# A top-k limit search that changes from bits to halved float steps after nine rounds

## The diff under test

The search loop becomes two loops. The first does nine rounds as before, which fixes sign and exponent. Then a float step is derived from the limit's exponent. Each of 22 further rounds, and one last move after them, adds or subtracts: the count's comparison gives 1 or 0, the move multiplies this and a constant by the step, adds the limit, and the instruction's accumulator output is the new limit; the step is then halved. All the new short operations have an accumulator output, also those whose sum nobody reads. Seven counts per round stay. The counts that ran in the old loop's last half turn, whose result was not used, are gone.

```diff
@@ -687,6 +687,14 @@
 def sel_memory(sb, m):
     m.sel_i = sb("selection_bits", [P, 6, NB - 1], I32)
     m.sel_n = sb("selection_counts", [P, 3, NB - 1])
+    m.sel_s = sb("selection_steps", [P, NB - 1])
+    m.sel_p = sb("selection_sides", [P, NB - 1, 2])
+    m.sel_a = sb("selection_sums", [P, 2, 1])
+    m.sel_w = sb("selection_moves", [P, 2, 2])
+
+
+EXPONENT_ROUNDS = 9
+MANTISSA_ROUNDS = 23
 
 
 def best_keys(nc, dve, steps, m, groups, k, work):
@@ -698,6 +706,7 @@
     part = lambda x, g: x[:, first[g]:first[g] + n[g]]
     found, cand, flip, bit, top, reach = (m.sel_i[:, q, :] for q in range(6))
     count, more, need = (m.sel_n[:, q, :] for q in range(3))
+    step, side = m.sel_s[:], m.sel_p[:]
     limit = flip.bitcast(F32)
     last = {}
     at = [0]
@@ -705,8 +714,14 @@
     def need_step(x):
         dve.wait_ge(steps.sem, at[0] + x)
 
+    def in_turn(g, ops):
+
+        def run(op):
+            need_step(last[g])
+            last[g] = steps.issued(op())
+        return [lambda op=op: run(op) for op in ops]
+
     def short_steps(g, update):
-
 
         f, c, fl, b, t, r, cn = (part(x, g) for x in (found, cand, flip, bit, top, reach, count))
         ops = []
@@ -719,11 +734,22 @@
                 lambda: V.tensor_scalar(fl, c, 31, -1, ALU.arith_shift_right, ALU.bitwise_xor),
                 lambda: V.tensor_tensor(fl, fl, t, ALU.bitwise_or),
                 lambda: V.tensor_tensor(fl, fl, c, ALU.bitwise_xor)]
-
-        def run(q, op):
-            need_step(last[g])
-            last[g] = steps.issued(op())
-        return [lambda q=q, op=op: run(q, op) for q, op in enumerate(ops)]
+        return in_turn(g, ops)
+
+    def half_steps(g):
+
+
+        cn, sd, st = (part(x, g) for x in (count, side, step))
+        unused = m.sel_a[:, g, 0:1]
+
+        def move(q):
+            t = first[g] + q
+            return V.tensor_scalar(m.sel_w[:, g, :], side[:, t, :], step[:, t:t + 1], limit[:, t:t + 1],
+                                   ALU.mult, ALU.add, accum_out=limit[:, t:t + 1])
+        ops = [lambda: V.tensor_scalar(sd[:, :, 0], cn, float(k), 0.0, ALU.is_ge, ALU.add, accum_out=unused)]
+        ops += [lambda q=q: move(q) for q in range(n[g])]
+        ops += [lambda: V.tensor_scalar(st, st, 0.5, 0.0, ALU.mult, ALU.add, accum_out=unused)]
+        return in_turn(g, ops)
 
     def counts(g, out, op, need_first):
         def run(q):
@@ -743,9 +769,26 @@
             for y in short[q * per:(q + 1) * per]:
                 y()
 
+    def rounds(number, per_turn, shorts):
+
+        start = steps.n
+        with dve.Fori(0, number) as r:
+            at[0] = per_turn * r
+            last[1] = start
+            side_by_side(counts(0, count, ALU.is_ge, [start]), shorts(1))
+            last[0] = last["counts"][-1]
+            side_by_side(counts(1, count, ALU.is_ge, [last[1]]), shorts(0))
+        assert steps.n - start == per_turn
+        steps.n += (number - 1) * per_turn
+        at[0] = 0
+
     steps.done(V.memset(found, 0), V.memset(bit, 1), V.memset(m.sel_n[:], 0.0))
     steps.done(V.tensor_scalar(bit, bit, 31, None, ALU.logical_shift_left))
     steps.done(V.tensor_copy(top, bit))
+    for q, t in enumerate(tiles):
+        if t.shape[0] < P:
+            steps.done(V.tensor_copy(found[:, q:q + 1], top[:, q:q + 1]))
+            steps.done(V.memset(found[:t.shape[0], q:q + 1], 0))
     for g in range(2):
         last[g] = steps.n
         for x in short_steps(g, False):
@@ -753,17 +796,20 @@
     need_step(steps.n)
     for x in counts(1, count, ALU.is_ge, [steps.n]):
         x()
-    per_turn = len(tiles) + 2 * 8
-    start = steps.n
-    with dve.Fori(0, 32) as r:
-        at[0] = per_turn * r
-        last[1] = start
-        side_by_side(counts(0, count, ALU.is_ge, [start]), short_steps(1, True))
-        last[0] = last["counts"][-1]
-        side_by_side(counts(1, count, ALU.is_ge, [last[1]]), short_steps(0, True))
-    assert steps.n - start == per_turn
-    steps.n += 31 * per_turn
-    at[0] = 0
+    rounds(EXPONENT_ROUNDS, len(tiles) + 2 * 8, lambda g: short_steps(g, True))
+    need_step(steps.n)
+    steps.done(V.tensor_scalar(step.bitcast(I32), flip, 0x7f800000, None, ALU.bitwise_and))
+    steps.done(V.tensor_scalar(step, step, 2.0 ** -126, 0.5, ALU.max, ALU.mult))
+    steps.done(V.memset(side[:, :, 1], -0.5))
+    rounds(MANTISSA_ROUNDS - 1, 2 * len(tiles) + 4, half_steps)
+    need_step(steps.n)
+    for x in counts(0, count, ALU.is_ge, [steps.n]):
+        x()
+    steps.done(V.memset(side[:, :, 1], -1.0))
+    for g in range(2):
+        last[g] = steps.n
+        for x in half_steps(g)[:-1]:
+            x()
     need_step(steps.n)
     for g in range(2):
         for x in counts(g, more, ALU.is_gt, [steps.n]):
```

## The computation

```python
def index_scores(q_idx, w_idx, k_idx):
    dots = jnp.einsum('bthd,bsd->bths', q_idx, k_idx).astype(jnp.float32)
    w = w_idx.astype(jnp.float32) * (IDX_HEADS * IDX_DIM) ** -0.5
    return jnp.einsum('bths,bth->bts', jax.nn.relu(dots), w)

def select_keys(scores, q_pos, n_keys, k_top):
    k_pos = jnp.arange(n_keys)
    causal = k_pos[None, None, :] <= q_pos[None, :, None]
    _, idx = lax.top_k(jnp.where(causal, scores, NEG_BIG), k_top)
    valid = idx <= q_pos[None, :, None]
    return idx, valid

def layer(l, x, attend, x0_re, x0_im):
    x = x + 0.5 * swiglu(rmsnorm(x, g_ffn1[l]), w1_gate[l], w1_up[l], w1_down[l])
    h = rmsnorm(x, g_mix[l])
    q, k, v, qi, ki, wi, u, gates = jnp.split(h @ w_in[l], PROJ_SPLITS, axis=-1)
    ...
    o_a = attend(l, q, k, v, qi, ki, wi).reshape(b, t, D_ATTN)
    y_s, xr, xi = s5_scan(u, x0_re, x0_im, a_re[l], a_im[l], log_dt[l], b_re[l], b_im[l],
                          c_re[l], c_im[l], d_skip[l])
    ...
```

## Baseline

| | before |
|---|---|
| device time, median of 3 runs (range) | 3091.74 us (3087.39 to 3092.32) |
| profiled execution: own time, span | 3075.62 us, 3073.8 us |
| busy in the span: TensorE, VectorE, ScalarE, GpSimd | 2596.8, 1276.9, 626.8, 888.8 us |
| counts (L733) on 128-row score tiles: first and last start | 1022.7 us, 1375.0 us |
| counts (L733): 128-row tiles, shortest and longest | 600 ns, 1282 ns |
| the read of the accumulator behind each of them, median | 82 ns |
| projection matmuls (L577), last start | 1363.3 us |
| last item of the mask in the chain of waits (VectorE, L782): start, length | 1410.32 us, 1.29 us |
| next item in that chain (a transfer of the sample rows): start | 1412.81 us |
| GpSimd's subtraction for a unit's weights (L553), 35 of them, mean | 2366 ns |

### Profiler output for the unedited kernel

How to read it: one execution, slowest core, us unless ns; L and a number is a source line. 1 busy time by engine, 2 the same in 40 slices (tenths; PEclk the granted TensorE clock), 3 DMA queues, 4 the chain that set the end, 5 groups by cost and what they waited for, 6 DMA issues and landing times.

```text
span 3073.8 us, 40875 instructions
## 1 busy us (share of the span) xinstructions
PE 2596.8 (84%) x16047; PEld 2424.6 (79%) x16047; DVE 1276.9 (42%) x2746; ACT 626.8 (20%) x1099; POOL 888.8 (29%) x549
## 2 busy tenths in 40 slices
PE   5999999999859899972827558588879999999996
PEld 4999999999847899971612446388769999999995
DVE  2222232222337899996723352233342222222224
ACT  4211111110133323311612110411131111111103
POOL 2522223322141111213970150032153323222210
PEclk9999999999979999986967555799989999999998
DMA  3211111210121222212224210151011211111101
GB/s 97 63 48 42 42 41 48 61 41 27 47 74 56 69 83 86 87 60 115 106 109 165 40 16 0 66 195 49 28 55 52 60 42 48 49 42 42 42 15 56
DMA packets 182779, 189.25 MB, mean 62 GB/s; under 512 B 18524, under 2 KB 164176, under 8 KB 179784
## 3 DMA queue, kind: packets, MB, share of 16 engines
q1 hardware_dynamic: 162584, 133.18, 14.4%
q0 software_dynamic: 2944, 35.65, 3.1%
q10 hardware_dynamic: 17120, 18.52, 1.7%
HBM read 160.10 MB, written 25.78 MB: 60 GB/s over the span
## 4 chain that ended last, share of the span: by engine, by line
PE 41%; DVE 11%; issue 9%; POOL 6%; ACT 2%; DMA 2%; SPq 0%; DVEq 0%; ACTq 0%; POOLq 0%
PE ps L232 16%; PE ps L248 8%; PE ps L1798 3%; PE ps L1784 3%; PE ps L577 2%; POOL x_T L1027 2%; POOL x_T L1023 2%; DVE x_T L733 2%; PE ps L1498 1%; PE ps L1538 1%; PE ps L1468 1%; DMA samples_attention<-q_sample_rows 1%; PE ps L1180 1%; PE ps L1496 1%; POOL normed_split L110 1%
## 5 line engine op out<-in xcount | busy, mean ns | idle before, releaser
L232 PE MATMUL ps<-normed_split,f_weights_split 128*128 128x344 f32 x6336 | 1012.6, 322 | 18.6 <-POOL normed_split L110 11.1
L232 PEld LDWEIGHTS ps<-normed_split,f_weights_split 128*128 128x128 f32 x6336 | 1007.9, 189 | 20.9 <-POOL normed_split L110 12.2
L248 PE MATMUL ps<-f_hidden_split,f_down_split 128*128 128x344 f32 x3168 | 505.0, 321 | 11.9 <-issue 11.9
L248 PEld LDWEIGHTS ps<-f_hidden_split,f_down_split 128*128 128x128 f32 x3168 | 501.9, 189 | 12.4 <-issue 12.4
L279 DVE TENSOR_TENSOR f_hidden<-f_silu,ps 128x344 f32<-128x344 f32 x132 | 67.7, 513 | 861.8 <-PE ps L232 853.3
L577 PE MATMUL ps<-normed_split,in_weights_split 128*128 128x344 f32 (+1 forms) x2520 | 410.7, 325 | 16.3 <-POOL normed_split L110 13.7
L577 PEld LDWEIGHTS ps<-normed_split,in_weights_split 128*128 128x128 f32 (+1 forms) x2520 | 402.6, 190 | 21.0 <-POOL normed_split L110 14.3
L289 DVE SCALAR_TENSOR_TENSOR x_T<-ps,x_T 128x344 f32<-128x344 f32 x528 | 272.8, 517 | 232.3 <-PE ps L248 232.3
L196 POOL TENSOR_TENSOR f_hidden_split<-f_hidden,f_hidden_split 128x344 fp32r<-128x344 f32 x132 | 122.7, 930 | 584.0 <-DVE f_hidden_split L282 584.0
L188 POOL TENSOR_TENSOR f_weights_split<-f_weights_raw,f_weights_split 128x1024 fp32r<-128x1024 f32 x88 | 210.4, 2412 | 81.9 <-ACT f_weights_split L150 81.9
L202 POOL TENSOR_TENSOR f_down_split<-f_down_raw,f_down_split 128x1024 fp32r<-128x1024 f32 x44 | 104.3, 2392 | 436.2 <-ACT f_down_split L166 436.2
(11 more groups left out here) (305 smaller groups left out, 2425.3 us busy)
## 6 DMA issues: line engine op xcount, KB each, us to landing
f_weights_raw<-in_w_gate SPq DMA_DIRECT2D x44, 512.0 KB, 3.9
f_weights_raw<-in_w_up SPq DMA_DIRECT2D x44, 512.0 KB, 4.0
f_down_raw<-in_w_down SPq DMA_DIRECT2D x44, 512.0 KB, 3.5
in_weights_raw<-in_w_in SPq DMA_DIRECT2D x34, 512.0 KB, 3.6
gates_T<-projected ACTq DMA_DIRECT2D x16, 516.0 KB, 2.7
gates<-gates_T SPq DMA_DIRECT2D x16, 516.0 KB, 4.5
x_meanwhile<-x_T SPq DMA_DIRECT2D x1, 4128.0 KB, 15.4
x_T<-x_meanwhile SPq DMA_DIRECT2D x1, 4128.0 KB, 17.1
```

Of the source, the lines that this page charges most:

```text
L232: mm = nc.tensor.matmul(m.ps[:, NCH * half + c, :CH], m.wh[:, 2 * e + half, a, k * P:(k + 1) * P], m.xn[:, k, b, cols(c)], start=(k == 0 a ...
L248: mm = nc.tensor.matmul(m.ps[:, 6 + n % 2, :CH], m.dh[:, e, a, o * P:(o + 1) * P], m.hh[:, 2 * par + e, b, cols(c)], start=(e == 0 and t = ...
```

## Timing with the edit

Run time went down by 1.4%.

| | before | after |
|---|---|---|
| device time, median (range) | 3091.18 us (3087.39 to 3092.32, 4 runs) | 3044.6 us (3041.12 to 3053.85, 4 runs) |
| ratio, 95% interval | | 0.9856 (0.9832 to 0.9881) |
| profiled execution: own time, span | 3075.62, 3073.8 us | 3041.12, 3039.0 us |
| search: start of the first and of the last count | 1022.7, 1375.0 us | 1026.2, 1334.9 us |
| length of the search by these two | 352.3 us | 308.7 us |

The kernel is faster by 46.6 us in the timed runs; the two profiled executions differ by 34.8 us of span. The stage with the search ends 36.0 us earlier (1412.3 - 1376.3), so it accounts for the whole difference of the spans. The other 11.8 us of the timed difference are not in the two traces: the profiled execution of the kernel before was 15.6 us quicker than its timed median, that of the kernel after only 3.5 us quicker than its own.

What follows compares the result with a forecast made beforehand. VectorE was taken to bound the projection stage. Holds gone, 31 us, less 13 us for dearer short operations gave 18 us, taken as 21 for overlap: from 3091.7 us to 3071 us, range 3052 to 3088 us.

Steps and rivals of the forecast that it cites:

- the main cause: Search, 22 new turns: with accumulating operations alone they lose 1.4 us of hold by GpSimd each, 31 us.
- the step that failed: Search turns: 11 new short operations at 0.26 us, 2.9 us, against 2.3 us for 16 old ones; costs 13 us.
- VectorE ends the stage: Projection stage: VectorE bounds it; up to some 45 us taken off the search shorten the span fully.
- such an overlap: Short operations: their fixed part partly overlaps the next operation, so the gain is taken as 21 us, not 18.
- the dropped counting pass and the new set-up cancel: Search: the dropped pass of group 1 saves 4 us; step set-up and unpaired last move cost about as much.
- The rival: Float turns: accumulating operations held too, or waiting longer, 0.35 us each; turn grows 1.5 us, 3125 us; slower 0.08.

## Looking back

### Why the prediction missed the size

The change made the kernel 46.6 us faster by the timed medians (3091.18 to 3044.6 us) and 34.8 us by the spans of the two profiled executions. The forecast was 3071 us, 21 us faster, with 3052 us as the lower end. It had the main cause right and nearly in full size; the step that failed is the price of the new short operations, which it took for dearer than the old ones and which are cheaper.

The main cause is the end of the holds. In these traces a plain short operation of VectorE that starts while GpSimd does its 2.4 us subtraction for the weights ends only when GpSimd ends; an operation with an accumulator output runs through. With GpSimd's subtraction cut to 8 of 1024 columns, work left out to see this, the search of the kernel before fell from 352.3 to 305.5 us, that of the changed kernel from 308.7 to 295.4 us. So the holds cost 46.8 us before and 13.3 us after, where nine rounds still have plain operations, and 33.5 of the 43.6 us by which the search became shorter are holds that are gone. Taking the unread accumulator outputs off again, two per group and turn, lengthened the search by 16.6 us and took the kernel to 3062.61 us.

The Trainium skill, page "SBUF — State Buffer", section "Who interferes with whom", describes such a lock: copies, casts and scalar operations can occupy the memory ports that VectorE shares with GpSimd when their operands meet certain conditions, an operation with two inputs in that memory contends with GpSimd's reads, and the form that writes out its accumulator is excepted. The traces agree in all three: the plain scalar comparison and halving rose to 432 and 422 ns, a scan went from 2.29 to 4.37 us, and the accumulating forms stayed at 155 and 158 ns. It also says that the later one waits for the whole of the other instruction; the held halving ended 0.03 us behind the subtraction.

Point by point:

- The forecast said that VectorE ends the stage, and that up to some 45 us are to be had there. This held. The stage ended 36.0 us earlier. By now little is left: VectorE's mask ended at 1376.3 us, TensorE's last unit with its evacuation (0.47 us) and transfer (2.65 us) at about 1370.
- It said that the 22 float turns lose their holds, 31 us. This held: the four searches give 33.5 us.
- It said that eleven accumulating operations cost more than sixteen plain ones, 2.9 against 2.3 us per turn or 13 us in all. This is the step that failed. An undisturbed turn went from 9.27 to 8.93 us, so 22 turns gained 7.5 us instead of losing 13. Both sizes were wrong. The old short operations were taken as what the recorded lengths of the seven counts, 6.93 us, leave of the turn, 2.3 us. But each recorded length overlaps the next operation by 0.07 to 0.08 us; by the starts of what follows them the counts hold 6.4 us, so the old short operations had 2.9 us. And the new ones have 2.5 us for eleven, 0.23 us each instead of 0.26, because several let an independent count start before they end. The forecast added 3 us to the gain for such an overlap; the two sizes together make 20.5 us.
- It let the dropped counting pass and the new set-up cancel. This was off by little: the search without holds is 10.1 us shorter, 7.5 of it from the turns, so they leave 2.6 us of gain.
- It left out that the mask comes to lie beside GpSimd's last subtractions and is held itself, which costs 4.0 us.
- The rival, that accumulating operations are held as well, occurred in no trace: none of the changed kernel's comparisons and halvings with an accumulator output took longer than 159 ns, and no move longer than 278 ns.

With the failed step at its measured size, the traces' sum is 33.5 + 10.1 - 4.0 = 39.6 us. The profiled execution of the changed kernel also reached the search 3.5 us later, which leaves 36.1 us, the gain of the stage (36.0 us) but for rounding. Why the timed medians differ by more stays open. The kernel before took between 3075.6 and 3096.7 us in twelve executions, and a second set of seven had a median of 3085.82 us, which would make the gain 41 us. One source of such a spread can be seen in the six traces, a fall of TensorE's clock in this stage that makes its last unit some 10 us later (the last section has the numbers); whether it lies behind the medians is not shown, as one execution of each kernel was traced.

The arithmetic can be had without accumulators. The float steps written with eight plain operations gave undisturbed turns of 7.36 us, held ones of 9.20 us, and the kernel 3046.02 us: the same as with accumulators, within what the runs can tell (3044.6 us). In its trace the search was 8.7 us shorter still, but TensorE ended late there. Fewer operations that are held and more that are not came out alike here.

### What to carry to other kernels

When a short operation of VectorE now and then takes many times its usual length, look at both timelines: if it ends where GpSimd's instruction ends (here 0.03 us behind it), it is held, though the profile books the time as busy and names no wait. On the critical path, give such operations an accumulator output, even an unread one, or use few of them; what they replace should be counted from starts to starts, not by the sum of recorded lengths. Then look at the plain operations behind the stretch, which move into the other engine's time, and at the engine that ends the stage next, for it caps the gain.

### What was not expected of the hardware

- The hold appeared at every size and type that was tried: plain operations on 3 or 4 columns, int32 and float, took up to 2.2 us longer beside GpSimd's subtraction, and a scan of 1024 columns 2.1 us longer.
- The hold also works the other way. With GpSimd's subtraction cut to 8 columns it usually took 0.22 us, but one that started at 1350.24 us, while VectorE had a masked comparison of 896 columns from 1350.04 to 1351.19 us, took 1.03 us and ended 0.08 us behind it. In the changed kernel the subtraction at 1350.63 us, which started inside a scan of VectorE, took 3.28 us instead of 2.40.
- An accumulating operation on two columns with two pointer scalars is recorded as 273 ns, one on 3 or 4 columns with constants as 155 ns. The next count starts 0.20 us after such a move starts, the next move that waits for it after 0.31 us.
- TensorE's last projection matmul started between 1363.3 and 1383.1 us in six traces whose TensorE programs are alike up to there, so an end of the stage is known to some 20 us only from one trace. Half of that goes with the clock: over 940 to 960 us the granted clock was 1.00 (2.4 GHz) in four traces, and 0.50 and 0.53 (1.2 GHz for nearly all of it) in the other two, the float steps with plain operations and the changed kernel without its unread sums. TensorE had been busy for 18.1 and 18.9 of the 20 us before that. Against the trace whose projection stage began within 0.4 us of theirs, their last projection matmul started 9.8 and 11.6 us later (1376.5 against 1366.7 us, and 1383.1 against 1371.5).
